# An eight-core block kernel: the silu gate of the second branch by seven block products, its weight folds in a phase of their own

## The edit

zb is also made by quads: 8 of them ("B", two zb blocks by 1024 tokens each), behind the 24 quads of before, in all 32. Their evictions differ: all four results go through silu on ScalarE into mixT. The TH differences of the second half of the tokens lay in mixT rows that zb's results now fill, so VectorE makes them once more (`dve_th_again`) in another place behind the last gate product. The last four quads are run in a mixed order. The folds stand behind all quads, M for heads 0 and 1 first, over five PSUM banks, evicted in turn by ScalarE and VectorE; the last block product of zb comes after the third fold. w_v's first half is loaded when the first eight folds are done, its second half after the last. v for tokens 0 to 511 and 512 to 1023 follow each other; VectorE makes half of the first layer norm's scaling. The transposes of W_s and their sums move to the k and v phase of the memory.

```diff
-FOLD = [("M", k, hp) for k in range(8) for hp in range(2)] + [("O", c, cg) for c in range(8) for cg in range(2)]
-def zb_groups(j):
-    return [g for tg in range(4) for g in (("zb", j, tg), FOLD[4 * j + tg])]
+FOLD = [("M", k, hp) for hp in range(2) for k in range(8)] + [("O", c, cg) for c in range(8) for cg in range(2)]
...
-for _j in range(7):
-    GROUPS += zb_groups(_j)
-GROUPS += v_groups(0) + zb_groups(7) + v_groups(1)
+GROUPS += FOLD + v_groups(0) + v_groups(1)
...
+QUADS += [("B", j, h) for j in (0, 2) for h in range(2)] + [("B", j, h) for h in range(2) for j in (4, 6)]
...
         def pe_fold(e, g):
             kind, a, b = g
-            ps = pe_bank(e, g)
+            n = FOLD.index(g)
+            ps = psf[FB[n % 5]]
+            if n >= 5:
+                e.wait_ge((s_fa, s_fd)[(n - 5) % 2], (n - 5) // 2 + 1)
+            else:
+                e.wait_ge(s_c12, NQ)
...
             if kind == "M":
                 if (a, b) == (0, 0):
                     e.wait_ge(s_wqt, 16)
...
-            for j in range(8):
-                if j == 7:
-                    pe_v(e, 0)
-                for tg in range(4):
-                    pe_group(e, "zb", j, tg)
-                    if (j, tg) == (0, 0):
-                        pe_q4(e, NQ - 1)
...
-                    pe_fold(e, FOLD[ringno(j, tg)])
+            pe_q1(e, 28)
+            pe_q5(e, 28)
+            pe_q4(e, 27)
+            pe_q1(e, 29)
...
+            for n in (30, 31):
+                pe_q1(e, n)
+                pe_q5(e, n)
+                pe_q4(e, n - 1)
+                pe_q6(e, n)
+                pe_q2(e, n)
+                pe_q3(e, n)
+                pe_q7(e, n)
+            for n, g in enumerate(FOLD):
+                pe_fold(e, g)
+                if n == 2:
+                    pe_q4(e, NQ - 1)
+            pe_v(e, 0)
             pe_v(e, 1)
             for i in range(7):
                 for hh in range(4):
-                    pe_sp(e, 4 * i + hh)
+                    if i > 0:
+                        pe_sp(e, 4 * i + hh)
                     pe_group(e, "u", *head(4 * i + hh))
+                    if i == 0:
+                        pe_sp(e, hh)
...
+        def act_silu22(e, n):
+            kind, j, h = QUADS[n]
+            e.wait_ge(s_c22, n + 1)
+            e.activation(out=mixT[:, 9 + j, (2 * h + 1) * 512:(2 * h + 2) * 512], in_=E5Q[:, n % 2, :],
+                         func=AF.Silu).then_inc(s_sil, 1)
...
+        def act_fold(e, n):
...
+            e.wait_ge(s_mm, GNO[FOLD[n]] + 1)
+            ps = psf[FB[n % 5]]
+            if kind == "M":
+                e.activation(out=km[:, a, b * 512:(b + 1) * 512], in_=ps[:, :], func=AF.Copy,
+                             scale=gx[:, a:a + 1]).then_inc(s_fa, 1)
...
+        def dve_th_again(e, no):
+
+            if no == 1:
+                e.wait_ge(s_cv, 32)
+                e.wait_ge(s_a, 16)
+                e.wait_ge(s_c12, NJ)
+            if no in (2, 4):
+                e.wait_ge(s_t, 8 + no // 2)
+            in0, in1 = {1: (HB(0, 3), HB(0, 2)), 2: (HB(1, 3), None), 3: (HB(1, 3), HB(0, 3)), 4: (HB(1, 2), None)}[no]
+            right = TH(no // 2, 1, NJ) if in1 is None else four(in1)
+            e.tensor_tensor(out=TH(no, 1, NJ), in0=four(in0), in1=right, op=ALU.subtract).then_inc(s_t, 1)
...
-            dve_q22(e, NQ - 1)
+            dve_q22(e, NJ - 1)
+            dve_taps(e, 15)
             dve_gate(e, 15)
...
+            dve_th_again(e, 1)
+            dve_q12(e, 24)
+            dve_q22(e, 24)
+            dve_th_again(e, 2)
+            dve_th_again(e, 3)
+            dve_sums(e, 13, 0)
+            dve_th_again(e, 4)
+            dve_q12(e, 25)
+            dve_q22(e, 25)
+            dve_sums(e, 13, 1)
+            dve_sums(e, 14)
...
+            for n in range(1, 32, 2):
+                dve_fold(e, n)
             for tt in range(4):
-                dve_stats(e, 1, tt)
+                dve_stats(e, 0, tt)
+            dve_stats(e, 1, 0)
+            dve_stats(e, 1, 1)
+            dve_norm(e, 8, 16)
+            dve_stats(e, 1, 2)
+            dve_stats(e, 1, 3)
...
-            for j in range(8):
-                pool_blocks(e, loaded, bi + 1 + PF)
-                loaded = max(loaded, min(bi + 1 + PF, len(BLOCKS)))
-                if j == 4:
-
-                    e.wait_ge(s_mm, GNO["M", 7, 1] + 1)
-                    for cg in range(2):
-                        e.dma_start(out=wv[cg], in_=w_v_v[:, :, cg * 512:(cg + 1) * 512]).then_inc(s_wv[cg], 16)
-                bi += 1
+            pool_blocks(e, loaded, len(BLOCKS) - 3)
+            e.wait_ge(s_mm, GNO["M", 7, 0] + 1)
+            e.dma_start(out=wv[0], in_=w_v_v[:, :, 0:512]).then_inc(s_wv[0], 16)
+            pool_blocks(e, len(BLOCKS) - 3, len(BLOCKS) - 1)
+            e.wait_ge(s_mm, GNO[FOLD[-1]] + 1)
+            e.dma_start(out=wv[1], in_=w_v_v[:, :, 512:1024]).then_inc(s_wv[1], 16)
             pool_stats(e, 0, 0)
             pool_stats(e, 0, 1)
```

More of the change, by code:

```diff
@@ L95, with sums_of @@
 NZ = {n: n - NX[n] for n in range(NQ + 1)}
-HELD = (7, NQ - 1)
+NSIL = {n: sum({"X": 0, "Z": 1, "B": 2}[q[0]] for q in QUADS[:n]) for n in range(NQ + 1)}
+HELD = (7,)
+def sums_of(n):
+    return n // 2 if n < 28 else 14 + n % 2
 PRODUCTS = []
-for _n in range(NQ):
+for _n in range(28):
     PRODUCTS += [(1, _n), (5, _n)]
@@ L113 @@
 KNO = {}
-for _k in ("gc", "xa", "za", "gb", "zb", "v", "u", "k", "vt", "M", "O"):
+for _k in ("gc", "xa", "za", "gb", "v", "u", "k", "vt"):
     for _n, _g in enumerate([g for g in GROUPS if g[0] == _k]):
         KNO[_g] = _n + 1
-NEXT = [GNO["k", 0, 0]] * 8 + [GNO["zb", 0, 0]] * (NQ - 8)
-SHARED = {NEXT[0] + 2: 8, NEXT[-1] + 2: NQ}
-HALO = {3: GNO["k", 0, 0], 4: GNO["zb", 0, 0]}
+NEXT = [GNO["k", 0, 0]] * 8 + [GNO[FOLD[0]]] * (NQ - 8)
+HALO = {3: GNO["k", 0, 0], 4: GNO[FOLD[0]]}
+FB = [(HALO[4] + n) % 3 for n in range(3)] + [3, 4]
 BLOCKS = [(kind, j) for j in range(3) for kind in ("gc", "xa")]
@@ L307, in xst, with TH, four, blocks_of @@
             return mixT[:, STAGE[i % NXS if i < 16 else i - 16], :].bitcast(F32)
-        def TH(no, h):
-            return mixT[:, 8 + 4 * h + no - 1, :].rearrange("p (k n) -> p k n", k=4)
+        def TH(no, h, n=0):
+            if h == 0:
+                row, off = {1: (14, 0), 2: (12, 0), 3: (12, 1024), 4: (14, 1024)}[no]
+                return mixT[:, row:row + 2, off:off + 1024].rearrange("p a (b n) -> p a b n", b=2)
+            if n < NJ:
+                return mixT[:, 7 + no, :].rearrange("p (a b n) -> p a b n", a=2, b=2)
+            return regB[:, 2048 * (no - 1):2048 * no].rearrange("p (a b n) -> p a b n", a=2, b=2)
+        def four(ap):
+            return ap.rearrange("p (a b) n -> p a b n", a=2)
         def HB(kh, tg):
             return hT[:, 4 * kh:4 * kh + 4, 2 + tg * 512:2 + (tg + 1) * 512]
+        def blocks_of(n):
+            kind, j, h = QUADS[n]
+            if kind == "B":
+                return ("zb", j), ("zb", j + 1)
+            return (("gc", j), ("xa", j)) if kind == "X" else (("za", j), ("gb", j))
         def WB(n, m, kh):
             kind, j, h = QUADS[n]
-            block = (("gc", "xa") if kind == "X" else ("za", "gb"))[m]
-            return wblk[:, BNO[block, j] % NSLOT, 4 * kh:4 * kh + 4, :]
+            return wblk[:, BNO[blocks_of(n)[m]] % NSLOT, 4 * kh:4 * kh + 4, :]
         def QB(n, b):
@@ L405, in build_program @@
         s_mm = sem("mm")
-        s_of = {k: sem("ev_" + k) for k in ("gc", "xa", "za", "gb", "zb", "v", "u", "k", "vt", "M", "O")}
+        s_of = {k: sem("ev_" + k) for k in ("gc", "xa", "za", "gb", "v", "u", "k", "vt")}
+        s_fa, s_fd, s_abd = sem("fa"), sem("fd"), sem("abd")
         s_halo, s_gch, s_yh = sem("halo"), sem("gch"), sem("yh")
@@ L553, in pe_block @@
             for k in range(4):
-                ins = e.matmul(out=psf[bank][:, :], lhsT=lhs[:, k, :], rhs=rhs[:, k, :], start=(first and k == 0),
+                moving = rhs[:, k // 2, k % 2, :] if len(rhs.shape) == 4 else rhs[:, k, :]
+                ins = e.matmul(out=psf[bank][:, :], lhsT=lhs[:, k, :], rhs=moving, start=(first and k == 0),
                                stop=(k == 3), skip_group_check=True)
@@ L576, in pe_q5 @@
                 e.wait_ge(s_c12, n - 1)
+            if n == 8:
+                e.wait_ge(s_rb, 8)
             if n in (1, 9):
@@ L614, in pe_q4 @@
                 e.wait_ge(s_t, 7 + n)
[L615 removed]
+            if n == 25:
+                e.wait_ge(s_t, 12)
+            pe_block(e, QB(n, 1), WB(n, 1, 1), TH(4, h, n), False)
         def pe_kv(e):
@@ L625, in pe_kv @@
                     pe_q4(e, 7)
+                if n == 6:
+                    e.wait_ge(s_wsm, 1)
+                    e.wait_ge(s_c12, 7)
+                    for hd in range(8):
+                        ins = e.transpose(out=psT[5][:, hd * 128:(hd + 1) * 128], in_=wsb[:, hd, :], identity=ident[:])
+                    ins.then_inc(s_wsT, 1)
+                if n == 10:
```

(153 more changed lines are left out.)

120 lines of the change are left out of this document (70 added, 50 removed).

## What the kernel has to compute

```python
def mixer_sublayer(h, w_in, conv_w, gm_ln_g, gm_ln_b, gm_ws, gm_bs, w_out):
    proj = h @ w_in                                            # (B, S, IN_DIM)
    gb, gc, xa, za, u, v, zb = jnp.split(proj, ...)            # 1024 columns each
    a = gb * causal_depthwise_conv(gc * xa, conv_w)
    a = a * jax.nn.silu(za)
    bo = chunked_spatial_gating(jax.nn.gelu(u), jax.nn.gelu(v), gm_ln_g, gm_ln_b, gm_ws, gm_bs)
    bo = bo * jax.nn.silu(zb)
    return jnp.concatenate([a, bo], axis=-1) @ w_out
...
def memory_cross_attention(h, m, w_q, w_kv, w_xo):
    q = (h @ w_q).reshape(b, s, X_HEADS, X_HEAD_DIM)
    k, vv = jnp.split(m @ w_kv, 2, axis=-1)
    scores = jnp.einsum("bshd,bmhd->bhsm", q, k)
    p = jax.nn.softmax(scores * (1.0 / math.sqrt(X_HEAD_DIM)), axis=-1)
    o = jnp.einsum("bhsm,bmhd->bshd", p, vv).reshape(b, s, D_MODEL)
    return o @ w_xo
...
        h = rms_norm(x, norm_mix_g[l])
        x = x + mixer_sublayer(h, ...)
        h = rms_norm(x, norm_x_g[l])
        m = rms_norm(mem, norm_mem_g[l])
        x = x + memory_cross_attention(h, m, ...)
    return rms_norm(x, norm_final_g)
```

## Baseline

| | |
|---|---|
| median of 3 runs | 662.0 us (lowest 661.11) |
| profiled execution | 661.55 us |
| span of its slowest core | 659.4 us (all cores 658.4 to 659.4) |
| granted TensorE clock, mean of each core | 0.996 to 0.998 |
| PE busy | 639.2 us (97%), 3536 matmuls |
| DVE, ACT, POOL busy | 433.2 us (66%), 344.2 us (52%), 179.5 us (27%) |
| chain that ended last | PE 86%, DVE 4%, DMA 4%, issue 3%, ACT 2% |

### Profiler output for the unedited kernel

The page is one execution under the profiler, slowest core; times in us unless marked ns, Lnnn a source line. Parts: engine busy times, 40 slices in busy tenths (PEclk is TensorE's granted clock), DMA queues, the critical chain, the costliest instruction groups (busy, mean ns, idle before and its releaser), DMA issues.

```text
span 659.4 us, 12109 instructions; the slowest of 8 cores (658.4 to 659.4 us)
## 1 busy us (share of the span) xinstructions
PE 639.2 (97%) x3536; PEld 313.6 (48%) x3536; DVE 433.2 (66%) x916; ACT 344.2 (52%) x696; POOL 179.5 (27%) x251
## 2 busy tenths in 40 slices
PE   6999999999999999999999999999999999999994
PEld 2756444474444445544444444444444444444442
DVE  3677988744778773432476766688686675865656
ACT  4763656544565663223677777733434434435354
POOL 2000512000110100020555766645522322323100
PEclk9999999999999999999999999999999999999999
DMA  8964698920988433066390230084434545454303
GB/s 199 236 194 106 87 156 121 126 35 1 129 118 139 55 44 49 0 78 99 40 153 3 36 47 0 2 161 96 105 105 143 142 103 124 120 137 127 81 17 128
DMA packets 57105, 63.31 MB, mean 96 GB/s; under 512 B 33617, under 2 KB 39889, under 8 KB 57042
## 3 DMA queue, kind: packets, MB, share of 16 engines
q0 software_dynamic: 17632, 27.56, 30.2%
q1 hardware_dynamic: 39120, 34.39, 19.7%
q10 hardware_dynamic: 290, 0.59, 0.3%
HBM read 74.10 MB, written 8.39 MB: 125 GB/s over the span
## 4 chain that ended last, share of the span: by engine, by line
PE 86%; DVE 4%; DMA 4%; issue 3%; ACT 2%; POOL 1%; DVEq 0%; SPq 0%; ACTq 0%; POOLq 0%
PE ps L554 22%; PE ps L493 20%; PE ps L758 11%; PE ps L738 8%; PE ps L663 8%; PE ps L717 7%; PE ps L694 3%; DMA sb_mixT<-x 3%; PE ps L628 2%; PE ps L680 1%; PE ps L650 1%; PE ps L642 1%; PE ps L468 1%; ACT sb_regB L997 1%; PE ps L510 1%
## 5 line engine op out<-in xcount | busy, mean ns | idle before, releaser
L493 PE MATMUL ps<-sb_regA,sb_regB 128*128 128x512 bf16 x712 | 166.4, 378 | 0.5 <-DVE sb_regB L1549 0.5
L493 PEld LDWEIGHTS ps<-sb_regA,sb_regB 128*128 128x128 bf16 x712 | 67.0, 97 | 71.8 <-issue 0.8
L554 PE MATMUL ps<-sb_mixT,sb_regB 128*128 128x512 bf16 x384 | 91.3, 379 | 1.1 <-DVE sb_regB L1464 0.8
L1951 POOL DMA_DIRECT2D sb_regB<-w_in x48 | 26.4, 556 | 222.2 <-PE ps L554 146.7
L554 PE MATMUL ps<-sb_regA,sb_regB 128*128 128x512 bf16 x288 | 70.0, 378 | 0.0
L554 PEld LDWEIGHTS ps<-sb_mixT,sb_regB 128*128 128x128 bf16 x384 | 37.2, 97 | 47.0 <-issue 2.5
L717 PE MATMUL ps<-sb_regB,sb_regA 128*128 128x512 bf16 x256 | 58.0, 379 | 0.0
L738 PE MATMUL ps<-sb_regB 128*128 128x512 bf16 x248 | 56.3, 379 | 1.5 <-DVE sb_regA L1624 0.9
L663 PE MATMUL ps<-sb_wout,sb_regA 128*128 128x512 bf16 x256 | 56.6, 379 | 0.0
L1162 ACT ACTIVATE sb_regB<-ps,sb_regB 128x256 bf16<-128x256 f32 x64 | 35.5, 559 | 29.6 <-DVE sb_regB L1609 29.4
L1022 ACT ACTIVATE sb_kvT<-ps 128x512 bf16<-128x512 f32 (+1 forms) x64 | 34.8, 543 | 30.0 <-PE ps L493 16.9
(11 more groups left out here) (191 smaller groups left out, 1023.1 us busy)
## 6 DMA issues: line engine op xcount, KB each, us to landing
sb_regB<-w_in POOLq DMA_DIRECT2D x48, 256.0 KB, 6.7
sb_mixT<-x SPq DMA_DIRECT2D x16, 512.0 KB, 6.9
sb_regA<-x SPq DMA_DIRECT2D x12, 512.0 KB, 4.6
out<-sb_regA SPq DMA_DIRECT2D x10, 512.0 KB, 2.6
sb_wout<-w_kv POOLq DMA_DIRECT2D x4, 1024.0 KB, 14.0
sb_wout<-w_out POOLq DMA_DIRECT2D x4, 1024.0 KB, 12.9
sb_wout<-w_qt POOLq DMA_DIRECT2D x1, 2048.0 KB, 20.4
sb_wout<-w_xo POOLq DMA_DIRECT2D x1, 2048.0 KB, 19.6
```

The source lines that it names most:

```text
L493: ins = e.matmul(out=ps[:, :], lhsT=wblk[:, slot, k, :], rhs=hT[:, k, 2 + tg * 512:2 + (tg + 1) * 512], start=(k == 0), stop=(k == 7))
L554: ins = e.matmul(out=psf[bank][:, :], lhsT=lhs[:, k, :], rhs=rhs[:, k, :], start=(first and k == 0), stop=(k == 3), skip_group_check=True)
L1951: e.dma_start(out=wblk[:, slot, :, :], in_=w_in_d[col:col + 128, :].rearrange("p (k n) -> p k n", k=8)).then_inc(s_wb[slot], 16)
```

## Expected

The prediction took TensorE to bound the kernel from the first zb group to the last fold: 662.0 - 7.0 (fewer matmuls) + 1.0 (quad 25) + 2.0 (w_v) = 658.0 us, range 655.2 to 661.2.

## Measured

The kernel needs nearly the same time, 0.38% less.

The changed kernel takes 659.0 us (median of 8 runs) against 661.55 us for the kernel before, measured beside it. The ratio is 0.9962, 95% interval 0.9945 to 0.9979: 2.5 us faster, inside 2%. Some executions of every kernel run several per cent longer at a lower granted clock; the ratios and intervals leave these out, while the medians count every execution.

What follows compares the result with a forecast made beforehand.

Steps and rivals of the forecast that it cites:

- TensorE bounds the stretch, and 32 matmuls fewer give 7.0 us: First zb group to last fold: TensorE busy 78.15 of 78.70 us; zb needs 224 matmuls for 256, saving 7.0 us.
- The fold phase is TensorE's: The 32 folds: 0.44 us each on TensorE; two evicting engines need about 0.75 us per pair that TensorE makes in 0.88.
- Five banks cover the tail of the last quad: Passage from last quad to first folds: five PSUM banks cover the quad's remaining evictions; no wait added to the sum.
- VectorE's second set of differences of h costs 1 us in quad 25, half at the second difference and half at the last product: Behind quad 23: VectorE's extra work makes quad 25's second difference and last product late, about 0.5 us each, 1 us.
- The wait for w_v costs 2 us, 0 to 4: Before v: w_v's first half, issued some 10.5 us ahead, takes 11.9 us to land; with its issue, 2 us, 0 to 4.
- The first norm is hidden: First layer norm: it hides behind the second v block and a u group, costing nothing.
- A slower kernel through w_v: w_v load behind weight blocks lands in 18.4 us or more; with VectorE's waits, near 665 us; slower by over 2%: 0.02.
- VectorE holding up each of quads 24 to 27: Quads 24 to 27: VectorE's chain waits at every quad; together with the late w_v load, waits pass 9 us.

## Review

### Why the prediction was right, and where it was off

The main cause of the outcome: seven block products for eight took 6.9 us from TensorE, but 2.4 us of it went into one load that the new order made late, and some 2 us more into waits at the ends of the fold phase and in one quad, so that 2.5 us were left. The load is that of w_v's first half. It lands where w_q lay, so it can only be issued when eight folds are done, 10.5 us before v wants it (9.8 us by the time its issue begins); on four of eight cores it took 12.2 to 13.0 us. With the first v block reading weights that were long there, the kernel took 656.74 us for 659.0 (ratio to the kernel before 0.9926 for 0.9962).

- **TensorE bounds the stretch, and 32 matmuls fewer give 7.0 us.** Right. With 32 matmuls put back into the quads (and the wait for w_v out) the way through them grew by 6.23 us, and 0.65 us of idle time was filled: 6.9 us.
- **The fold phase is TensorE's.** Right. A fold takes 0.436 us of TensorE (0.44 was forecast); the evictions take 0.75 and 0.69 us on VectorE, 0.69 and 0.60 us on ScalarE, and both engines wait between them. Its price came out by luck in part: the forecast took it as what the rest of the stretch left over, at 0.221 us a matmul where they start 0.216 us apart, and left out 16 small matmuls for W_s (0.9 us), and the two nearly cancel.
- **Five banks cover the tail of the last quad.** Wrong: it counted banks but not what each of the first folds waits for. The first fold waits for VectorE's eviction of a result of the last quad, 0.71 us on every core. At the other end, which the forecast put at nothing without a reason, the first v product waits for the last of the 32 evictions, since its banks were those of folds: 0.94 us on the cores where w_v is there in time. None of this was in the sum.
- **VectorE's second set of differences of h costs 1 us in quad 25, half at the second difference and half at the last product.** Right in kind, but half of it stood elsewhere, and it was large in size: 0.65 us in all. The product with the second difference came 0.27 us late; the last product of quad 25 did not wait, while the last product of quad 24 came 0.33 us late, behind VectorE's first difference.
- **The wait for w_v costs 2 us, 0 to 4.** The cause was right, and the price of 2.4 us in the time is within its bounds, but by luck in part. The forecast reckoned one landing of 11.9 us, read on one core of the kernel before, for all cores. It was 8.3 to 9.3 us on four cores, whose wait is hidden under the 0.94 us, and 12.2 to 13.0 us on four, which waited 2.7 to 3.5 us; and three of these then ran v at half clock for some microseconds, 1.4 to 1.7 us more, which the forecast did not have. The four cores lost 2.5 to 3.9 us where all is counted; in the time of the slowest core 2.4 us of it show, as cores come to v up to 3.5 us apart for other reasons.
- **The first norm is hidden.** Right: the spatial products show no wait in the changed kernel. The kernel before lost 0.4 us in front of the first of them (from 325.33 to 332.64 us on core 0 for 32 matmuls, 6.9 us of work), which is gone.
- **A slower kernel through w_v.** With the load issued eight folds later all eight cores waited, up to 5.7 us, seven of them with half clock behind it, and the kernel took 663.49 us, 0.33% over the one before. So this road was real, 3.5 us of issue time away; the changed kernel did not take it. Its other half, VectorE holding up each of quads 24 to 27, did not come: after the 0.65 us at quad 25 the quads run without a gap.

One wait of the kernel before has gone with the order, 0.55 us in front of a zb group whose bank a fold still held (core 0):

```profile
252.59 1.89 PE L493 MATMUL ps<-sb_regA,sb_regB 128*128 128x512 bf16 x8 [0.55 <-DVE sb_regB L1549]
```

On a core that has w_v in time the sum reads -6.9 + 0.7 (first fold) + 0.7 (quad 25) + 0.9 (v's banks) - 0.5 (zb group) - 0.4 (spatial product) = -5.5 us. Without the wait for w_v the spans of the eight cores fell by 5.2 us on the mean, and the time by 4.9 us (0.9926). The 16 small matmuls for W_s, 0.9 us, left this stretch for an earlier one and are not in the sum: zb's first product starts later than its first group did before, on the mean of the cores by 0.4 us in the changed kernel and 1.1 us in the run without the wait. With the 2.4 us of w_v, -2.5 us is the time measured. The forecast of -4.0 had 2 us for w_v, 1 us for quad 25 and nothing for the 1.6 us at the two ends of the fold phase or for the 0.9 us of waits that went; its range, 6 us wide, holds with several of these terms wrong.

### What to carry to other kernels

When a phase is pulled together, read both of its ends: what its first item waits for, and what has to be evicted before its banks go to the next phase; here each end cost 0.7 to 0.9 us that no count of banks or throughput shows. A load into a buffer that the phase itself frees has a deadline, and it is met by the slowest of all cores: take the slow landing of the worst core, not a typical one, and keep other loads of the same moment out of the way, the core's own too: being issued later did not put them behind it. Moving two weight blocks of 256 KB, not needed for long, behind the next load gave 2.5 us.

### What the runs showed of the hardware

**Of two neighbouring cores that load at once, one is slow.** In the traces of the changed kernel and of the four experiments the cores 0 and 1, 2 and 3, 4 and 5, 6 and 7 landed w_v's first half at different speeds, and in all 20 pairs the core that issued it first also had the shorter landing (each core's time counts from its own start). In the changed kernel the issues and landings were 301.8 us and 8.3 us on core 0, 303.1 us and 12.9 us on core 1; 302.5 and 12.6 on core 2, 302.1 and 9.3 on core 3; 302.6 and 8.8 on core 4, 303.4 and 13.0 on core 5; 302.6 and 12.2 on core 6, 301.5 and 8.5 on core 7. Nothing stood ahead of it in core 0's queue (DMA share 0.02 between 298 and 302 us). Also with the two weight blocks behind it kept back, so that each core moved nothing but w_v's half, 1.05 MB, the slower core of each pair took 10.5 to 10.9 us and the quicker one 8.3 to 9.5 us. That the two share something is inferred from this; a run with one core of a pair idle was not made.

The Trainium skill, "HBM Reference", section "Specifications (TRN2)", says that the two cores of a domain share its bandwidth, and that a change bound by DMA is to be measured with both at work. The traces agree in so far as of two neighbours loading at once one was slow in every pair; from issue to landing they had 105 to 111 and 135 to 142 GB/s in the changed kernel, and no run here shows that it is this bandwidth which held the slow one back.

**A load issued later does not stay behind the one before it.** In the changed kernel u5 and u6, two weight blocks of 256 KB each, were issued behind w_v's first half in the same core's queue, and by the time this had landed, 1.15 to 1.43 MB had been moved for its 1.05 MB. When u5 and u6 were kept back, the slow landings were 10.5 to 10.9 us; in the four other traces they were 11.2 to 13.0 us. The quick ones were 8.3 to 9.5 us, and 8.1 to 10.0 us elsewhere. In the changed kernel the slow cores had moved 0.23 to 0.38 MB beyond w_v's half, the quick ones 0.11 to 0.21 MB, and lost next to nothing by it. How much of the slow cores' loss is due to their own u5 and u6, and how much to the neighbour's, stays open.

**A short wait can cost TensorE its clock, and does not always.** In the changed kernel the waits at v were 2.7, 3.1, 3.4 and 3.5 us; behind the first three the granted clock was 0.50 for some microseconds, 1.2 GHz, and v took 15.4 to 15.7 us, behind the longest it stayed at 1.00 and v took 13.97 us. With the load later, waits of 3.7 us and more were all followed by it (up to 16.9 us), one of 2.3 us was not. So the length of the wait alone does not decide it. The Trainium skill, "TensorE: Matmul & The Clock Gate", Part 1, describes the half rate as set by how busy TensorE has been lately; these rows agree with that in kind.
